# Expert passes of three lanes, and expert results stored to rows of their own

**Profiler page.** One profiled execution on the slowest core, in us unless ns is written; L12 is line 12 of the kernel. 1 busy time (PEld: TensorE's weight loads), 2 busy tenths in 40 slices (PEclk: granted clock), 3 DMA queues, 4 the chain that ended last, 5 costly groups with the idle time before them and its releaser, 6 DMA issues. The chain is left out here.

```text
span 3088.5 us, 44515 instructions
## 1 busy us (share of the span) xinstructions
PE 2835.8 (92%) x12375; PEld 1229.9 (40%) x12376; DVE 1119.7 (36%) x1821; ACT 1186.7 (38%) x1333; POOL 976.3 (32%) x951
## 2 busy tenths in 40 slices
PE   5999989988999999999948998889899999999995
PEld 2445544443333333333315544445443333333332
DVE  2212215532333333333316633745613333333332
ACT  1211002213555555555522102742225555555550
POOL 1100010045555555455520000100065555545550
PEclk7999999989999999999978999999899999999997
DMA  8430356417988898999676102013168899999995
GB/s 333 178 143 1 121 211 238 178 51 288 344 296 295 290 324 282 376 370 327 174 250 232 39 1 58 1 62 143 49 239 310 292 365 353 373 379 363 362 317 183
DMA packets 152619, 709.59 MB, mean 230 GB/s; under 512 B 38402, under 2 KB 39710, under 8 KB 95836
## 3 DMA queue, kind: packets, MB, share of 16 engines
q1 hardware_dynamic: 91348, 539.96, 44.4%
q0 software_dynamic: 58160, 157.64, 19.4%
q10 hardware_dynamic: 3032, 11.02, 0.9%
HBM read 622.55 MB, written 121.51 MB: 241 GB/s over the span
## 5 line engine op out<-in xcount | busy, mean ns | idle before, releaser
L1977 PE MATMUL ps<-arena,bc 128*64 x2224 | 982.1, 594 | 16.1 <-DVE bc L2071 10.1
L1978 PE MATMUL ps<-ht,bc 128*64 128x512 f32 x2224 | 982.2, 594 | 0.0
L1936 POOL DMA_INDIRECT bc<-h,kv x580 | 585.6, 1010 | 208.9 <-issue 178.4
L2037 ACT COPY ht<-arena 128x2048 f32 x282 | 521.8, 1897 | 156.4 <-issue 95.9
L1977 PE MATMUL ps<-arena,st 128*64 x1112 | 510.0, 602 | 25.3 <-issue 17.3
L1977 PEld LDWEIGHTS ps<-arena,bc 128*64 128x64 f32 x2224 | 294.6, 137 | 573.1 <-issue 570.6
L1978 PE MATMUL ps<-ht,st 128*64 128x512 f32 x1112 | 510.0, 602 | 0.0
L2071 DVE STREAM_TRANSPOSE bc<-bc 128x1024 f32<-128x1024 f32 x141 | 290.6, 2061 | 20.7 <-DMA bc<-h,kv 20.7
L1978 PEld LDWEIGHTS ps<-ht,bc 128*64 128x64 f32 x2224 | 294.6, 137 | 0.0
L1977 PEld LDWEIGHTS ps<-arena,st 128*64 128x64 f32 x1112 | 153.9, 139 | 345.7 <-issue 345.7
L2051 ACT COPY ht<-arena 128x2048 f32 x139 | 264.3, 1901 | 48.8 <-DMA arena<-exp_w_down 43.6
(11 more groups left out here) (259 smaller groups left out, 2993.0 us busy)
## 6 DMA issues: line engine op xcount, KB each, us to landing
arena<-exp_w_gate SPq DMA_DIRECT2D x128, 1024.0 KB, 9.9
arena<-exp_w_up SPq DMA_DIRECT2D x128, 1024.0 KB, 15.9
arena<-exp_w_down SPq DMA_DIRECT2D x128, 1024.0 KB, 17.3
arena<-ada_w POOLq DMA_DIRECT2D x40, 1024.0 KB, 7.9
xres<-st SPq DMA_DIRECT2D x28, 512.0 KB, 4.0
arena<-y SPq DMA_DIRECT2D x28, 512.0 KB, 5.6
y<-gt SPq DMA_DIRECT2D x20, 512.0 KB, 5.9
bc<-h,kv POOLq DMA_INDIRECT x580
```

What stands on the lines that cost most here:

```text
L1936: g.indirect_dma_start(out=self.rows(parity)[:, c * 256:(c + 1) * 256], out_offset=None, in_=h2, in_offset=bass.IndirectOffsetOnAxis(ap=m. ...
L1977: te.matmul(out[0:UNIT], lhs[:, 0:UNIT], first, start=start, stop=stop)
L1978: return te.matmul(out[UNIT:P], lhs[:, UNIT:P], second, start=start, stop=stop)
L2037: a.copy(held[:, k], ring[:, k]).then_inc(self.held_gu, 1)
```

**Starting point.**

| what | before |
|---|---|
| median of 3 runs | 3097.85 us (3092.07 to 3099.49) |
| profiled execution, its span | 3088.5 us |
| TensorE busy (PE) | 2835.8 us, 92% |
| ScalarE busy (ACT) | 1186.7 us, 38% |
| VectorE busy (DVE) | 1119.7 us, 36% |
| GpSimd busy (POOL) | 976.3 us, 32% |
| DMA moved | 709.59 MB, mean 230 GB/s |
| mean granted clock of TensorE | 0.964 of full speed |

**Computes.**

```python
def swiglu(x, w1, w3, w2):
    return (jax.nn.silu(x @ w1) * (x @ w3)) @ w2

# moe: scores, the six experts of a token and their gates
scores = jax.nn.sigmoid((xf @ router_w).astype(jnp.float32))
_, idx = lax.top_k(scores + router_b.astype(jnp.float32), TOP_K)
g = jnp.take_along_axis(scores, idx, axis=-1)
g = g / (jnp.sum(g, axis=-1, keepdims=True) + 1e-20) * ROUTED_SCALE
return routed_experts(xf, idx, g.astype(xf.dtype), w1, w3, w2) + swiglu(xf, sw1, sw3, sw2)

# routed_experts: y of a token is the sum over its six (token, expert) pairs of
#   swiglu(x[token], w1[e], w3[e], w2[e]) * gate        (1024 -> 256 -> 1024)
# between the layers:
x = x + gt2 * out[:b * s].reshape(b, s, d)
xc = xc + cgt2 * out[b * s:].reshape(b, lc, d)
```

**Modification.** The rows of an expert are now padded to a multiple of 32, with 64 as the least. A pass of 128 rows has three lanes: one of 64 rows, which reads the ring directly, and two of 32 rows, whose weights are copied. A list word per pass tells the ring slots of the three lanes. VectorE copies the first quarter of the copied gate and up weights and half of the down weights, ScalarE the rest, and there is one place per lane, not two that alternate. On TensorE the down product of the pass before is cut in two halves, which stand after each half of gate and up. Each result row is stored to a row of its own in DRAM (eight rows per token, of which six are for the experts and one for the shared expert), so the stores don't add and don't wait for each other, and the y tensors are not set to zero in the projection stage of layer 0 any more. The norm stage of layer 1 reads the seven rows in quarters of the columns, GpSimd and VectorE add them; in the output stage TensorE sums four of the seven rows and VectorE three. The routing tables have more steps.

```diff
 UNIT = P // 2
-HALF_Y = TOK
+HALF_UNIT = UNIT // 2
+ROWS_Y = 8
+SHARED_ROW = 6
...
+    Y_BUFFERS = 3
+    QUARTER = D // 4
+    Y_ROWS = SHARED_ROW + 1
+
+    def y_part(self, i):
+
+        n = self.Y_ROWS * self.QUARTER
+        at = (KT * ODD_IN, W_COLS + LT * QW, W_COLS + LT * QW + n)[i % self.Y_BUFFERS]
+        return self.m.arena[:, at:at + n].rearrange("p (k n) -> p k n", k=self.Y_ROWS)
+
+    def load_y(self, sp, t):
+
+        for q in range(4):
+            i = 4 * t + q
+            if i >= self.Y_BUFFERS:
+                sp.wait_ge(self.summed, i - self.Y_BUFFERS + 1)
+            sp.dma_start(self.y_part(i), self.m.y_of_tile(0, t)[:, 0:self.Y_ROWS, q * self.QUARTER:(q + 1) * self.QUARTER]).then_inc(
+                self.yl[i % self.Y_BUFFERS], 16)
+
     def pool(self, pool):
         if self.side:
             self.side.pool(pool)
+        if self.layer:
+            for i in range(4 * NT):
+                y = self.y_part(i)
+                pool.wait_ge(self.yl[i % self.Y_BUFFERS], 16 * (i // self.Y_BUFFERS + 1))
+                self.nc.gpsimd.tensor_tensor(y[:, 0:3], y[:, 0:3], y[:, 4:7], ALU.add).then_inc(self.paired, 1)
 
     def hrow(self, t):
-        o = (4 + t % 2) * TOK
+        if self.layer:
...
-                    v.tensor_tensor(self.yin(t), self.yin(t), self.yin2(t), ALU.add)
+                    total = self.hrow(t)
+                    if t >= 2:
+                        dve.wait_ge(self.transposed, t - 1)
+                    for q in range(4):
+                        i = 4 * t + q
+                        dve.wait_ge(self.paired, i + 1)
+                        v.tensor_reduce(total[:, q * self.QUARTER:(q + 1) * self.QUARTER],
+                                        self.y_part(i)[:, 0:4].rearrange("p k n -> p n k"), AX.X, ALU.add).then_inc(self.summed, 1)
                     dve.drain()
-                    v.tensor_tensor(self.yin(t), self.yin(t), m.gt[:, c * D:(c + 1) * D], ALU.mult)
+                    v.tensor_tensor(total, total, m.gt[:, c * D:(c + 1) * D], ALU.mult)
+                    dve.wait_ge(self.xl[t % 2], 16 * (t // 2 + 1))
                     dve.drain()
-                    v.tensor_tensor(x, x, self.yin(t), ALU.add).then_inc(self.x_new, 1)
+                    v.tensor_tensor(x, x, total, ALU.add).then_inc(self.x_new, 1)
                 dve.wait_ge(self.squared, t + 1)
                 v.tensor_scalar(m.rstd[:, t:t + 1], m.ss[:, t:t + 1], 1.0 / D, EPS, ALU.mult, ALU.add).then_inc(self.varied, 1)
...
         sp.dma_start(m.st[:, 0:512], bcast(io["ev_b_s"][0].rearrange("g p -> (g p)"))).then_inc(self.bias, 16)
-        sp.wait_ge(self.zero, 1)
-        for y in m.y:
-            for r in range(HALF_Y, 2 * HALF_Y, P):
-                sp.dma_start(y[r:r + P, :], m.gt[:, 0:D]).then_inc(self.zeroed, 16)
-        sp.wait_ge(self.zeroed, 16 * 2 * NT)
-
-    def pool(self, pool):
...
-        dve.drain()
-        v.tensor_scalar(cnt, cnt, 6, 6, ALU.logical_shift_right, ALU.logical_shift_left)
+        first_rows, last_row, edge = self.gt(self.FIRST_ROWS, NE), self.gt(self.LAST_ROW, NE), self.gt(self.EDGE, NE)
+        v.tensor_scalar(cnt, counts, float(HALF_UNIT - 1), None, ALU.add)
+        v.tensor_scalar(filled, counts, 0.0, None, ALU.is_gt)
+        dve.drain()
+        v.tensor_scalar(cnt, cnt, 5, 5, ALU.logical_shift_right, ALU.logical_shift_left)
         dve.drain()
         v.tensor_copy(pad, cnt)
         dve.drain()
-        v.tensor_scalar(filled, pad, 0.0, None, ALU.is_gt)
+
+        v.scalar_tensor_tensor(pad, filled, float(UNIT), pad, ALU.mult, ALU.max)
...
-        return self.m.ht[:, parity * 2 * KT * DE:(parity + 1) * 2 * KT * DE]
-
-    def held_down(self):
-        return self.m.ht[:, 4 * KT * DE:4 * KT * DE + 2 * D]
+    def held(self, lane):
+        n = 2 * KT * DE
+        return self.m.ht[:, lane * n:(lane + 1) * n].rearrange("p (h k n) -> p k h n", h=2, k=KT)
+
+    def held_down(self, lane):
+        at = 4 * KT * DE + lane * D
+        return self.m.ht[:, at:at + D].rearrange("p (k n) -> p k n", k=2)
+
+    def hold_quarter(self, eng, sources, q):
+
+        k = slice(2 * q, 2 * q + 2)
+        for lane, at in enumerate(sources):
+            ring = self.m.arena[:, ds(at, 2 * KT * DE)].rearrange("p (h k n) -> p k h n", h=2, k=KT)
+            last = self.copy(eng)(self.held(lane)[:, k], ring[:, k])
+        return last
+
+    def hold_down(self, eng, sources, half):
+
+        for lane, at in enumerate(sources):
+            ring = self.m.arena[:, ds(at + 2 * KT * DE, 2 * D)].rearrange("p (k n) -> p k n", k=2)
+            last = self.copy(eng)(self.held_down(lane), ring[:, :, half * BANK:(half + 1) * BANK])
+        return last
+
+    def copy(self, eng):
...
-        def scatter(b, tile, at):
+        def scatter(b, tile, at, stored):
             pool.wait_ge(self.y_d, b + 1)
-            wait_some(pool, self.added, 16 * b)
-            pool.sem_inc(self.y_free)
             settle(pool, self.pool_settled)
             g.indirect_dma_start(out=m.y[self.layer], out_offset=bass.IndirectOffsetOnAxis(ap=m.index[:, at:at + 1], axis=0),
-                                 in_=self.y_tile(tile), in_offset=None, compute_op=ALU.add,
-                                 bounds_check=2 * HALF_Y - 1, oob_is_err=False).then_inc(self.added, 16)
-
-        pool.sem_inc(self.y_free)
+                                 in_=self.y_tile(tile), in_offset=None,
+                                 bounds_check=ROWS_Y * TOK - 1, oob_is_err=False).then_inc(stored, 16)
+
         self.fetch(pool, 2, 0)
 
         def body(b, parity, first):
             self.fetch(pool, b + 3, 1 - parity)
             if not first:
-                scatter(b - 1, 1 - parity, 5 * (1 - parity) + 4)
+                scatter(b - 1, 1 - parity, 5 * (1 - parity) + 4, self.stored[1 - parity])
 
         final = self.blocks(pool, body)
         pool.wait_ge(self.index, final + 5)
-        scatter(final, 2, 10)
-        pool.wait_ge(self.added, 16 * final + 16)
+        scatter(final, 2, 10, self.final_stored)
+        pool.wait_ge(self.final_stored, 16)
+        for parity in range(2):
+            pool.wait_ge(self.stored[parity], ((final + (1 - parity)) // 2) * 16)
         for parity in range(2):
...
+        def lanes(out, lhs, double, singles, start, stop):
+
+            te.matmul(out[0:UNIT], lhs[:, 0:UNIT], double, start=start, stop=stop)
+            for lane, w in enumerate(singles):
+                rows = slice(UNIT + lane * HALF_UNIT, UNIT + (lane + 1) * HALF_UNIT)
+                last = te.matmul(out[rows], lhs[:, rows], w, start=start, stop=stop)
+            return last
...
+        def down(b, at, half):
+            if half == 0:
+                pe.wait_ge(self.ht_sb, b + 1)
+                pe.wait_ge(self.held_d0, b + 1)
+                wait_some(pe, self.y_d, b)
+            else:
+                pe.wait_ge(self.held_d1, b + 1)
+            ring = m.arena[:, ds(at + 2 * KT * DE, 2 * D)].rearrange("p (k n) -> p k n", k=2)
+            for k in range(2):
+                last = lanes(m.bank(4 + half), m.st[:, D + 512 + k * P:D + 512 + (k + 1) * P],
+                             ring[:, k, half * BANK:(half + 1) * BANK], [self.held_down(i)[:, k] for i in range(2)],
+                             k == 0, k == 1)
             last.then_inc(self.down, 1)
 
-        pe.sem_inc(self.down)
+        def gate_up(b, at, parity, half):
+            ring = m.arena[:, ds(at, 2 * KT * DE)].rearrange("p (h k n) -> p k h n", h=2, k=KT)
+            out = m.bank(0).rearrange("p (h n) -> p h n", h=2)
+            for q in (2 * half, 2 * half + 1):
+                if q == 0:
+                    pe.wait_ge(self.held_a, b + 1)
+                else:
+                    pe.wait_ge(self.held_b, 3 * b + q)
+                for k in (2 * q, 2 * q + 1):
+                    last = lanes(out, self.rows_t(parity)[:, k * P:(k + 1) * P], ring[:, k],
+                                 [self.held(i)[:, k] for i in range(2)], k == 0, k == KT - 1)
+                last.then_inc(self.gate_up, 1)
+
+        for _ in range(2):
+            pe.sem_inc(self.down)
 
         def body(b, parity, first):
+            at = self.lane_at(self.lane_word(pe, b), 0)
             if first:
                 pe.wait_ge(banks_read, count)
             else:
+                before = self.lane_at(self.lane_word(pe, b - 1), 0)
...
+            gate_up(b, at, parity, 0)
             if not first:
-                down(b - 1, self.rank(pe, 0, b - 1))
+                down(b - 1, before, 0)
+            gate_up(b, at, parity, 1)
+            if not first:
+                down(b - 1, before, 1)
 
         final = self.blocks(pe, body)
         turn_h(final)
-        down(final, self.rank(pe, 0, final))
+        at = self.lane_at(self.lane_word(pe, final), 0)
+        down(final, at, 0)
...
-        def hold_down(b):
-            rank = self.rank(act, 1, b)
-            self.loaded(act, rank, self.w_down, 16)
```

(170 more changed lines are left out.)

169 lines of the change are left out of this document (87 added, 82 removed).

**After the run.** The edit cost 56.9% of the run time.

The changed kernel takes 4859.3 us (median of 4 runs, 4857.17 to 4860.99), against 3098.67 us before (median of 4 runs): a ratio of 1.569, with a 95% interval of 1.567 to 1.572. It is 57% slower.

What follows compares the result with a forecast made beforehand. TensorE was taken to set the pace in the experts, with DMA also full in layer 1. Terms -134 - 20 + 75 + 57 + 5 = -17 us, with half of the stalls about 0, gave 3,090 us, range 3,015 to 3,165.

Steps and rivals of the forecast that it cites:

- -17 us: Whole run: sum of the savings and costs, -134 - 20 + 75 + 57 + 5, before any stalls.
- 38 us of stalls: Expert passes: allowance of 0.3 us a pass for the doubled copies on ScalarE and VectorE, held half likely.
- A pass was priced at 10.75 us: Experts: TensorE sets the pace, 18.6 passes in a 200 us window, so about 10.75 us a pass.
- Padding in steps of 32: Experts: steps of 32 beyond the first 64 rows give 12.5 passes fewer, saving 134 us.
- Loads of seven y rows: Layer 1 norm: y loads and four more VectorE reductions take a tile from 9.0 to 16 to 17 us, costing 75 us.
- The plain stores: Ends of both layers and layer 1 DMA: stores without adds shorten each last store and relieve DMA, 20 us for both.
- the longer tables: Routing tables: their greater length costs 5 us.
- The output: Output stage: reads 29 MB instead of 8 MB and can't start before the last store, 57 us more.
- The doubled copies: Expert passes: ScalarE about 9 us and VectorE 7 to 8 us of a 10.75 us pass; they fit with little slack.
- The bad case named for the slower side: Experts: the doubled copies make each of some 126 passes 0.6 us longer, ending at 3,150 us.

**Why the prediction was wrong.**

The main cause: TensorE does not run a lane of 64 rows beside lanes of 32 rows. In the kernel before, the two lanes of 64 rows ran at the same time, and a step took 0.86 us; with lanes of 64, 32 and 32 the wide lane runs alone, then the two narrow ones, 1.99 us a step and 24.26 us a pass in place of about 10.75 us. With that split alone put into the kernel before (its second unit as two lanes of 32 rows, all else unchanged) the time went from 3095.9 to 4932.2 us. With one width put back into the changed kernel it fell from 4859 to 3234 us, with two lanes of 64 rows, or to 3260 us, with four lanes of 32, so the number of lanes is not the cause either (in both, some rows are multiplied by another expert's weights, at the same count of passes). The Trainium skill, TensorEngine Tiling (Array Packing), section Key Properties, says that "Changing tiling mode (not just tile) drains the TensorE"; if the width of a lane is taken as such a mode, the trace agrees: each change of width cost 0.134 us beside the lost overlap, and halving their number saved 203 us.

Point by point, for the forecast of 3,090 us (3,015 to 3,165), with an even chance on either side (by its own terms, -17 us and half of 38 us of stalls, it should have said 3,100 us, which changes nothing here):

- A pass was priced at 10.75 us and only the number of passes was taken to change, as if three lanes would run side by side like two. This is the step that failed. It cost 128 x 13.5 = 1,730 us by the steady rate of before. The forecast did not ask whether the shapes that run together were still of one kind; the rows of before show pairs of equal width only and gave no right to carry their overlap over.
- Padding in steps of 32 was said to save 12.5 passes. It saved 11 (139 to 128), 1.5 too few or some 16 us; the direction held.
- Loads of seven y rows were said to bring the norm of layer 1 from 9.0 to 16 or 17 us a tile, 75 us in all. Right in kind, too small: a tile takes 20.8 us, 11.8 us more, and between the layers 133 us were added (112 us in the run with two lanes of 64). VectorE's timeline of the changed kernel in this stage (start, length, line, operation, names):

```profile
2646.78 1.23 DVE L563 TENSOR_TENSOR arena<-arena,gt 128x1024 f32<-128x1024 f32 x1
...
2652.59 2.67 DVE L577 TENSOR_TENSOR arena<-arena,bc 128x1024 f32<-128x1024 f32 x1
2655.78 5.61 DVE L560 TENSOR_REDUCE arena<-arena 128x256 f32<-128x1024 f32 x3
2665.53 1.93 DVE L560 TENSOR_REDUCE arena<-arena 128x256 f32<-128x1024 f32 x1 [4.14 <-POOL arena L453]
2667.55 1.23 DVE L563 TENSOR_TENSOR arena<-arena,gt 128x1024 f32<-128x1024 f32 x1
```

  A reduction of four y rows took 1.9 us, not 1.2 us, which makes 7.5 us a tile. The fourth piece of a tile has no buffer until the first is summed, and then has to be loaded and added up by GpSimd; VectorE waits 4.1 us for it here and about as long in the other tiles. In six of the ten tiles, where GpSimd's addition had begun before it, the last addition of the norm (L577) took 2.67 us in place of 1.23 us. One addition of 1.2 us fell away. The way was foreseen; the size of the reduction and the slower addition were not.
- The plain stores were given 20 us, with the shorter end of each layer, and the longer tables 5 us of loss. With one width the DMA engines moved 393 GB/s at a share of 0.98 in a window of layer 1, where it had been 361 GB/s at 1.01. That fits lighter stores but does not show them: no run changed the stores alone, and their worth in time stays open. Up to the first scaling of results, tables included, that run lost 14 us.
- The output was said to get 57 us longer; 51 us were measured from the last scaling of results to the end (60.3 to 110.9 us).
- The doubled copies were given 0.3 us a pass at even odds, 0.6 us as the bad case. In the changed kernel they cost nothing, since TensorE was busy 200 of 200 us. With two lanes of one width TensorE waited 0.57 us at a down product in every second pass: passes took 10.9 and 11.4 to 11.5 us by turns, where a steady pass of before took 10.74 us. That is 0.46 us a pass on the mean, about 58 us in all, between the two figures. In those passes VectorE's copy of the down weights begins 0.6 us later. The pattern is the same at DMA shares of 0.74 and 0.98, so late weights are not a likely cause of it; what delays that copy was not tested.
- The bad case named for the slower side, 0.6 us more a pass by the copies and a time of 3,150 us, was not what happened: the loss was on TensorE, 13.5 us a pass, and not in the copies.
- Without the mixed widths the change would not have paid either: the run with two lanes of one width, with all its other parts, is 138 us slower than before. Eleven passes less, at 0.7 us more for each of the rest (0.46 us in the steady passes, the rest of it in a few long ones), shorten the experts by 34 us in its profile, while the stretch with the norm, the output and the start up to the first results take 112, 52 and 14 us more.

**What to carry to other kernels.**

In these runs (float32, 512 columns an instruction) lanes of TensorE's columns ran side by side only when all of them had the same width: two of 64 rows or four of 32 rows took 0.43 us for one instruction each, while 64, 32 and 32 took twice that and 0.134 us for every change. Before a packing is made finer, put the new mix of shapes alone into the old kernel and look at the starts of its matmuls in the trace; that one run would have answered this case. And when sums are moved from where results are written to where they are read, count the bytes of the reading stages: here, with seven rows in place of two, the stretches with the reading stages grew by some 160 us (112 and 52 us, in the run with two lanes of 64 rows), and nothing hid it.

**What the runs showed of the hardware that was not expected.**

- Matmuls on lanes of different width wait for each other, even where they use different columns and different weights. With two slabs grouped, four wide ones took 1.86 us, and the eight narrow ones, two at a time, 1.84 us after them.
- Four narrow lanes cost as much time in a step as two wide ones, 0.43 us an instruction, though they are twice as many instructions.
- A copy of 1,024 columns takes VectorE 0.69 us and ScalarE 1.04 us, so the half of the down weights and the quarter of gate and up that VectorE took were cheaper there.
- A reduction on VectorE of four rows of 256 columns into one took 1.9 us, while the multiplication of 1,024 columns by the gate beside it took 1.23 us.
- An addition on VectorE of 1,024 columns took 2.67 us in place of 1.23 us in the six tiles of the norm in which an addition of GpSimd had begun before it.
